# A 1024-token feed-forward as seven half-size block products instead of eight, with normalised tokens and gated activations kept in DRAM

## The chip, the cores and the metric

The program runs on the eight cores of one Trainium2 chip: every core works alone. A core has TensorE (PE, matrix products; PEld in the tables is its loading of stationary blocks), VectorE (DVE), ScalarE (ACT), GpSimd (POOL) and SyncE (SP, which here only issues DMAs). The metric is the device time of the slowest core in microseconds (us). Cores 0 to 3 are die 0, cores 4 to 7 die 1.

## The reference

One decoder layer on x of 1024 tokens and 1024 channels, in float32:

```python
x = x + 0.5 * swiglu(rms_norm(x, ffn1_norm[l]), ffn1_w_gate[l], ffn1_w_up[l], ffn1_w_down[l])
x = x + hybrid_mixer(rms_norm(x, mix_norm[l]), w_in[l], ...)
x = x + 0.5 * swiglu(rms_norm(x, ffn2_norm[l]), ffn2_w_gate[l], ffn2_w_up[l], ffn2_w_down[l])
return rms_norm(x, final_norm)
...
def swiglu(h, w_gate, w_up, w_down):
    return (jax.nn.silu(h @ w_gate) * (h @ w_up)) @ w_down
```

D_FF is 2816. Each core delivers 128 tokens of the output.

## The kernel before

A core computes the first feed-forward for a whole window of 1024 tokens (the mixer needs all of them), the mixer's projections and recurrence, and the second feed-forward for its own 128 tokens only. Channels lie on partitions: `x[:, d, :]` is channel block d (128 channels) by 1024 tokens.

Every fp32 product is made of three. An operand a is split into a_hi (ACT rounds it to fp32r) and a_lo = a - a_hi (DVE), and a product is hi*hi + hi*lo + lo*hi, each a matmul of a 128x128 stationary block against 512 tokens.

The weights come as a stream of 128x1024 tiles ("units", 512 KB): SP loads unit n (`load_unit`), ACT makes `w_hi` (`split_hi`), DVE makes `w_lo` (`split_lo`), PE waits for it (`ready`). Of the first feed-forward's 66 units, 22 are blocks of w_gate, 22 of w_up and 22 of w_down. `pe_ffn` runs over the 22 column blocks f: gate product, up product (`products`, 8 channel blocks x 3 x 2 token halves = 48 matmuls each), and half a pair's down product (`pe_down`, 48 matmuls), whose result DVE adds into x at once (`dve_xadd`). RMSNorm's factor rstd is a number per token, so it is applied after the products (`dve_gs`, `dve_us` multiply by `rstd_b`); the products start as soon as the first channel block of x, times the gain, has been split, and the sum of squares is gathered meanwhile (ACT squares, POOL adds into `sqacc`).

Behind the last pair the same norm is made for the mixer, channel block by channel block (`act_norm_hi`, `dve_norm_tile`, POOL again), and `pe_project` starts with the gate rows (U_GATES, 32 matmuls), U_KM (48) and, between them, the transposes of the statistics. Each engine runs its own program in order; only semaphores tie them. A waiting instruction holds all that stands behind it on its engine, and SP's waits hold every later DMA.

## Time and profile before

| | us |
|---|---|
| median of 3 runs | 1124.11 (1123.42 to 1231.19) |
| span of the profiled execution (core 1, the slowest) | 1132.0 |
| first matmul of the feed-forward | 8.98 |
| last matmul of the feed-forward's last down product ends, gate rows start | 740.66 |
| first U_QM matmul | 765.60 |

The page is of one execution on core 1. "L525" is a line of the kernel; a group is all instructions of a line with the same tiles; "idle before" is the engine's idle time in front of them and what ended it. The windows give each engine's busy time in a stretch, the clock granted to TensorE as a share of full speed, the share of the DMA engines' time in use, and GB/s. The share PE 97% counts pipelined matmuls whose ends are modelled, so the spacing of starts is read instead.

### The profile page before, as it was taken

The page shows a single profiled execution, that of the slowest core. Times are in us where ns is not written, and L with a number is a line of the kernel's source. Part 1 is how long each engine was busy: PE and PEld are TensorE (multiplying, and loading weights), DVE is VectorE, ACT ScalarE, POOL GpSimd, SP SyncE. Part 2 cuts the span into 40 slices and gives each one's busy share as a digit, 9 for nine tenths or more (in the row PEclk, how much of TensorE's full clock was granted, in tenths as well). Part 3 has the DMA queues.
Part 4 walks back from the last instruction along what each step waited for, and adds up shares of the span by engine and source line. Part 5 has one row for each costly group of instructions (what it writes and reads, how often), then busy time and mean ns, then how long its engine had stood idle before and what let it go on. Part 6 is the DMA issues. An engine that isn't in the chain of part 4 may idle for free. (4 is left out here: it accounts for less than half of the span.)

```text
span 1132.0 us, 12146 instructions; the slowest of 8 cores (1116.6 to 1132.0 us)
## 1 busy us (share of the span) xinstructions
PE 1103.6 (97%) x4982; PEld 911.2 (80%) x4982; DVE 626.9 (55%) x699; ACT 395.9 (35%) x495; POOL 61.4 (5%) x33
## 2 busy tenths in 40 slices
PE   5999999999999999999999999989999999999997
PEld 3788888888888888888888888768878888888885
DVE  5644444333444433344444333888996566789885
ACT  6321111111111111111111111456665556778763
POOL 4200000000000000000000000240030000200000
PEclk9999999999999999999999999999999999888887
DMA  9121110111111111111110111052333346999992
GB/s 254 57 75 38 56 53 22 56 56 56 53 40 56 31 44 56 56 56 38 56 56 19 56 56 56 19 149 75 117 96 113 103 118 177 306 328 325 332 323 80
DMA packets 33183, 116.54 MB, mean 103 GB/s; under 512 B 3944, under 2 KB 4712, under 8 KB 33128
## 3 DMA queue, kind: packets, MB, share of 16 engines
q1 hardware_dynamic: 33128, 115.76, 32.9%
q8 instruction: 40, 0.66, 0.2%
q14 instruction: 15, 0.12, 0.0%
HBM read 115.22 MB, written 0.52 MB: 102 GB/s over the span
## 5 line engine op out<-in xcount | busy, mean ns | idle before, releaser
L525 PE MATMUL ps<-ra,w_hi 128*128 128x512 f32 x1504 | 405.4, 391 | 16.7 <-DVE ra L2053 9.0
L525 PEld LDWEIGHTS ps<-ra,w_hi 128*128 128x128 f32 x1504 | 281.9, 188 | 79.1 <-issue 10.6
L525 PE MATMUL ps<-ra,w_lo 128*128 128x512 f32 x752 | 232.2, 390 | 0.0
L525 PEld LDWEIGHTS ps<-ra,w_lo 128*128 128x128 f32 x752 | 141.4, 188 | 29.6
L502 DVE TENSOR_TENSOR w_lo<-w_raw,w_hi 128x1024 fp32r<-128x1024 f32 x107 | 134.0, 1271 | 56.4 <-ACT w_hi L475 56.2
L757 DVE SCALAR_TENSOR_TENSOR x<-ps,x 128x1024 f32<-128x1024 f32 x88 | 107.7, 1224 | 76.0 <-PE ps L660 76.0
L475 ACT CAST w_hi<-w_raw 128x1024 fp32r<-128x1024 f32 x108 | 112.3, 1045 | 89.4 <-PE ps L660 76.5
L709 ACT CAST h_hi<-t_b 128x1024 fp32r<-128x1024 f32 x22 | 23.1, 1050 | 260.9 <-DVE t_b L745 260.9
L660 PE MATMUL ps<-h_hi,w_hi 128*128 128x512 f32 x352 | 108.7, 390 | 0.8 <-DVE x L757 0.8
L763 DVE TENSOR_TENSOR t_a<-ps,rstd_b 128x1024 f32<-128x1024 f32 x22 | 26.9, 1224 | 148.5 <-PE ps L525 145.2
L660 PE MATMUL ps<-h_lo,w_hi 128*128 128x512 f32 x352 | 108.4, 389 | 0.0
L660 PE MATMUL ps<-h_hi,w_lo 128*128 128x512 f32 x352 | 108.4, 389 | 0.0
L705 ACT ACTIVATE t_a<-t_a 128x1024 f32<-128x1024 f32 x22 | 23.3, 1060 | 219.8 <-DVE t_a L763 219.8
L740 DVE TENSOR_TENSOR t_b<-ps,rstd_b 128x1024 f32<-128x1024 f32 x22 | 26.9, 1224 | 128.3 <-PE ps L525 128.3
L660 PEld LDWEIGHTS ps<-h_hi,w_hi 128*128 128x128 f32 x352 | 65.8, 188 | 15.5 <-DVE x L757 2.0
L660 PEld LDWEIGHTS ps<-h_lo,w_hi 128*128 128x128 f32 x352 | 66.1, 188 | 13.8
L660 PEld LDWEIGHTS ps<-h_hi,w_lo 128*128 128x128 f32 x352 | 66.1, 188 | 13.8
L646 POOL TENSOR_TENSOR sqacc<-sqacc,sq 128x1024 f32<-128x1024 f32 x8 | 22.6, 2827 | 707.1 <-ACT sq L588 706.7
L600 DVE SCALAR_TENSOR_TENSOR ra<-x,col,ra 128x1024 fp32r<-128x1024 f32 (+1 forms) x16 | 37.9, 2394 | 4.0 <-ACT ra L577 4.0
L502 DVE TENSOR_TENSOR w_lo_late<-w_raw_late,w_hi_late 128x1024 fp32r<-128x1024 f32 x25 | 29.4, 1218 | 0.2 <-ACT w_hi_late L475 0.2
L749 DVE TENSOR_TENSOR h_lo<-t_b,h_hi 128x1024 fp32r<-128x1024 f32 x22 | 26.8, 1217 | 2.2 <-ACT h_hi L709 2.2
L745 DVE TENSOR_TENSOR t_b<-t_b,t_a 128x1024 f32<-128x1024 f32 x22 | 26.8, 1217 | 0.2
(391 smaller groups left out, 1325.5 us busy)
## 6 DMA issues: line engine op xcount, KB each, us to landing
w_raw<-w_stream SPq DMA_DIRECT2D x128, 512.0 KB, 4.1
w_raw_last<-w_stream SPq DMA_DIRECT2D x38, 512.0 KB, 15.2
w_raw_late<-w_stream SPq DMA_DIRECT2D x28, 512.0 KB, 15.7
x<-x_t SPq DMA_DIRECT2D x7, 512.0 KB, 13.1
w_raw_keys<-w_stream SPq DMA_DIRECT2D x7, 512.0 KB, 4.3
w_raw_mid<-w_stream SPq DMA_DIRECT2D x6, 512.0 KB, 5.3
...
```

Of the source, the lines that this page charges most:

```text
L475: nc.scalar.copy(w_hi[slot(n)][:], w_raw[raw(n)][:]).then_inc(s_whi, 1)
L502: nc.vector.tensor_tensor(w_lo[slot(n)][:], w_raw[raw(n)][:], w_hi[slot(n)][:].bitcast(F32), ALU.subtract).then_inc(s_wlo, 1)
L525: mm = nc.tensor.matmul(o, wt[slot(n)][:, w], a[:, k, t], start=(k == 0 and i == 0), stop=(k == KT - 1 and i == 2))
L600: nc.vector.scalar_tensor_tensor(ra_lo[:, d, tokens], x[:, d, tokens], col[:, g:g + 1], ra_hi[:, d, tokens].bitcast(F32), ALU.mult, ALU.su ...
L660: mm = nc.tensor.matmul(d_ps[:, t * HALF:(t + 1) * HALF], wt[slot(n)][:, w], h[:, 2 * par + j, t * HALF:(t + 1) * HALF], start=(j == 0 and ...
L705: nc.scalar.activation(t_a[:], t_a[:], ACT.Silu).then_inc(s_silu, 1)
L709: nc.scalar.copy(h_hi[:, f % 4, :], t_b[:]).then_inc(s_hhi, 1)
L740: nc.vector.tensor_tensor(t_b[:], src[:], rstd_b[:], ALU.mult).then_inc(s_us, 1)
L745: nc.vector.tensor_tensor(t_b[:], t_b[:], t_a[:], ALU.mult).then_inc(s_h, 1)
L749: nc.vector.tensor_tensor(h_lo[:, f % 4, :], t_b[:], h_hi[:, f % 4, :].bitcast(F32), ALU.subtract).then_inc(s_hlo, 1)
L757: nc.vector.scalar_tensor_tensor(x[:, d, :], ps[2 + d % 2][:], 0.5, x[:, d, :], ALU.mult, ALU.add).then_inc(s_xadd, 1)
L763: nc.vector.tensor_tensor(t_a[:], src[:], rstd_b[:], ALU.mult).then_inc(s_gs, 1)
```

## The change

It replaces the first feed-forward. Tokens (2 halves), input channels (2 halves) and output columns are taken as 2x2 blocks of a matrix product, and a product of 2x2 blocks is made by seven block products instead of eight, in the variant with the fewest sums.

Up side: x is first normalised (scaled by rstd and gain) and kept as four quarters `xs`; seven right operands `b_op` are made once from sums of quarters (`dve_x_t`, T1 to T4), each split. For each of the 11 pairs of column blocks, four raw quarter tiles (gate and up side by side) are loaded, DVE makes four sums in place (S1 to S4), and PE runs seven units of 24 matmuls, 77 units in all, in the order 1, 2, 6, 5, 7, 3, 4. A unit accumulates in PSUM onto an earlier one (6, 7 and 4 on `chain(p)`, 3 on ps2), and ACT copies the intermediate value out between (`act_m1_out`, `act_m6_out`, `act_m5_out`), DVE adds (`dve_c11`, `dve_c22`, `dve_c12`). Then Silu, multiply, four sums for the down side (t1 to t4), and the seven operands of the pair are split and written to DRAM (`hidden_d`, 512 KB each, 77 stores).

Down side: seven products in the order 4, 5, 7, 6, 1, 3, 2, each 6 units (5 of 24 matmuls over two pairs, one of 12), each pair's operand read back from DRAM into one of 8 tiles `hid_in`; weights in four quarters `raw_a` to `raw_d`, with sums between them; DVE adds each product into one, two or four quarters of x. x itself is loaded again for this (two DMAs of 2 MB), since its place held the quarters and the stores.

The join: the upper half of the channels (d 4 to 7) is final one product earlier, so its norm is made during the last product, and `pe_project` runs gates(4..7), U_KM(4..7), gates(0..3), U_KM(0..3).

The rest of the program is the same.

```diff
+C_GAIN = 0
+C_EPS = 3 * KT
+C_BI = C_EPS + 1
+C_BF = C_BI + 1
+C_CONV = C_BF + 1
+N_COLS = C_CONV + 5 * 2 * MH
+KH = KT // 2
+PAIR_ORDER = (1, 2, 6, 5, 7, 3, 4)
+SEQ = ([(0, 1), (0, 2), (1, 1), (1, 2)] + [(p, j) for p in range(2) for j in PAIR_ORDER[2:]]
+       + [(p, j) for p in range(2, PAIRS) for j in PAIR_ORDER])
...
+        def dve_s1(dve, p):
+            raw_landed(dve, p, 3)
+            raw_landed(dve, p, 4)
+            before = raw_at[p, 5][1]
+            if before is not None:
+                dve.wait_ge(s_wlo, before + 1)
+            nc.vector.tensor_tensor(raw_tile(p, 5)[:], raw_tile(p, 3)[:], raw_tile(p, 4)[:],
+                                    ALU.add).then_inc(f["w_sum"], 1)
+        def dve_s4(dve, p):
+            dve.wait_ge(*sum_done(p, S2))
+            dve.wait_ge(*low_done(p, 2))
+            nc.vector.tensor_tensor(raw_tile(p, 2)[:], raw_tile(p, 2)[:], raw_tile(p, 1)[:],
+                                    ALU.subtract).then_inc(f["w_sum"], 1)
...
+        def act_m1_out(act, p):
+            act.wait_ge(s_unit, UNIT_OF[p, 1] + 1)
+            if p > 0:
+                act.wait_ge(*made(p - 1, "t1"))
+                act.wait_ge(f["store_lo"], store_of(p - 1, 1) + 1)
+            nc.scalar.copy(gu11[:], two(chain(p))).then_inc(f["out"], 1)
+        def dve_c22(dve, p):
+            dve.wait_ge(*taken(p, "m5"))
+            dve.wait_ge(s_unit, UNIT_OF[p, 7] + 1)
+            nc.vector.tensor_tensor(gu22[:], gu22[:], two(chain(p)), ALU.add).then_inc(f["c"], 1)
...
+        def dve_store(dve, p, j):
+            k = store_of(p, j)
+            dve.wait_ge(f["store_hi"], k + 1)
+            s = store[k % STORE_SLOTS]
+            nc.vector.tensor_tensor(s[:, 1, :], hidden_of[j][0], s[:, 0, :].bitcast(F32),
+                                    ALU.subtract).then_inc(f["store_lo"], 1)
...
+        def dve_scale(dve, q):
+            dve.wait_ge(s_rbc, q % 2 + 1)
+            for k in range(KH):
+                if k % 2 == 0:
+                    x_landed(dve, q, k // 2)
+                    dve.wait_ge(s_sq, 4 * (q % 2) + 2 * (q // 2) + k // 2 + 1)
+                g = KH * (q // 2) + k
+                nc.vector.scalar_tensor_tensor(xs[q][:, k, :], xs[q][:, k, :], col[:, g:g + 1], spread_out(q % 2),
+                                               ALU.mult, ALU.mult).then_inc(f["scaled"], 1)
...
+        def up_product(pe, n):
+            p, j = SEQ[n]
+            out_t = {2: ps[1], 5: ps[2], 3: ps[2]}.get(j) or chain(p)
+            opens = j in (1, 2, 5)
+            w = slice(0, P)
+            for k in range(KH):
+                for g in range(2):
+                    w = slice(g * HALF + k * P, g * HALF + (k + 1) * P)
+                    for i, (wt, hl) in enumerate(((w_hi, 0), (w_hi, 1), (w_lo, 0))):
+                        mm = nc.tensor.matmul(out_t[:, g * HALF:(g + 1) * HALF], wt[n % SLOTS][:, w],
+                                              b_op[j][:, hl, k, :], start=(opens and k == 0 and i == 0),
+                                              stop=(k == KH - 1 and i == 2), skip_group_check=True)
+            mm.then_inc(s_unit, 1)
+        def pe_up(pe):
+            pe_sums(pe, 0)
+            pe_rstd(pe, 0)
+            pe_sums(pe, 1)
+            for n in range(UP_UNITS):
+                p, j = SEQ[n]
+                if p == 0:
+                    pe.wait_ge(f["b_lo"], 2 * (PAIR_ORDER.index(j) + 1))
+                pe.wait_ge(s_wlo, n + 1)
+                if j == 1 and p >= 2:
+                    pe.wait_ge(*made(p - 2, "h21"))
+                if j == 2 and p >= 1:
+                    pe.wait_ge(*made(p - 1, "c11"))
+                if j == 6:
+                    pe.wait_ge(*taken(p, "m1"))
+                if j == 5 and p >= 1:
+                    pe.wait_ge(*made(p - 1, "c12"))
+                if j == 7:
+                    pe.wait_ge(*taken(p, "m6"))
+                if j == 3:
+                    pe.wait_ge(*taken(p, "m5"))
+                if j == 4:
+                    pe.wait_ge(*made(p, "c22"))
+                up_product(pe, n)
+                if n == 0:
+                    pe_rstd(pe, 1)
+        def act_up(act):
+            act.wait_ge(s_ones, 1)
+            nc.scalar.activation(one["turn2"][:], ones[:], ACT.Sqrt)
+            act.wait_ge(s_const, 16)
+            for q, c in ((0, 0), (0, 1), (2, 0), (2, 1)):
+                act_squares(act, q, c)
+            window_hi(act, 0)
+            act_root(act, 0)
+            for q in (1, 3):
+                for c in range(2):
+                    act_squares(act, q, c)
+                    act_right(act, {1: 1, 3: 2}[q], c)
+                if q == 1:
+                    window_hi(act, 1)
+            act_root(act, 1)
+            nc.scalar.activation(one["turn2"][:], ones[:], ACT.Silu)
+            for n in range(UP_UNITS):
...
+        def dve_up(dve):
+            nc.vector.memset(ones[:], 1.0).then_inc(s_ones, 1)
+            dve.wait_ge(s_const, 16)
+            dve_rstd(dve, 0)
+            dve_scale(dve, 0)
+            window_lo(dve, 0)
+            dve_right(dve, 1)
+            dve_scale(dve, 2)
+            window_lo(dve, 1)
+            dve_right(dve, 2)
+            for n in range(UP_UNITS):
+                p, j = SEQ[n]
+                if n == 0:
+                    window_lo(dve, n + 2)
+                    dve_rstd(dve, 1)
+                    dve_scale(dve, 1)
+                    dve_scale(dve, 3)
+                    dve_x_t(dve, 1)
+                    dve_x_t(dve, 2)
+                elif n == 1:
+                    dve_s1(dve, 0)
+                    dve_s3(dve, 0)
+                    window_lo(dve, n + 2)
+                    dve_s2(dve, 0)
+                    dve_right(dve, 6)
+                elif n == 2:
+                    window_lo(dve, n + 2)
+                    dve_right(dve, 5)
+                elif n == 3:
+                    window_lo(dve, n + 2)
+                    dve_x_t(dve, 3)
+                    dve_right(dve, 7)
+                else:
+                    dve_tail(dve, n)
+                    if j == 6:
+                        dve_c11(dve, p)
+                    if j == 3:
+                        dve_c22(dve, p)
+                    if j == 4:
+                        dve_c12(dve, p)
+                    window_lo(dve, n + 2)
+                    dve_tail_stores(dve, n)
+                    if j == 6:
+                        dve_s4(dve, p)
+                        dve_h(dve, p, "11")
+                        if p == 0:
+                            dve_right(dve, 3)
+                    if j == 5:
+                        if p == 0:
+                            dve_x_t(dve, 4)
+                            dve_right(dve, 4)
+                        dve_store(dve, p, 1)
+                    if j == 7 and p + 1 < PAIRS:
+                        dve_s1(dve, p + 1)
+                        dve_s3(dve, p + 1)
+                        if p == 0:
+                            dve_s2(dve, 1)
+                    if j == 3:
+                        dve_h(dve, p, "22")
+                        dve_store(dve, p, 3)
+                    if j == 4:
+                        if 0 < p < PAIRS - 1:
+                            dve_s2(dve, p + 1)
+                        dve_h(dve, p, "12")
+                        dve_t1(dve, p)
+                    if n >= UP_UNITS - 2:
+                        dve_down_sum(dve, n + 3)
+        def pe_down(pe):
+            for n in range(UP_UNITS, ALL_UNITS):
+                i, u = divmod(n - UP_UNITS, DOWN_GROUPS)
+                if u == 0:
+                    if i == 0:
+                        pe.wait_ge(*made(PAIRS - 1, "c12"))
+                        pe.wait_ge(*made(PAIRS - 2, "h21"))
+                    elif i == 1:
+                        pe.wait_ge(*made(PAIRS - 1, "c11"))
+                        pe.wait_ge(*made(PAIRS - 1, "h21"))
+                    else:
+                        pe.wait_ge(s_xadd, XADDS[i - 2])
+                pe.wait_ge(s_wlo, n + 1)
+                for p in range(2 * u, min(2 * u + 2, PAIRS)):
+                    k = hidden_index(i, p)
+                    pe.wait_ge(s_hid[k % HIDDEN_SLOTS], 16 * (k // HIDDEN_SLOTS + 2))
+                    h = hid_in[k % HIDDEN_SLOTS]
+                    for m in range(KH):
+                        w = slice(p % 2 * HALF + m * P, p % 2 * HALF + (m + 1) * P)
+                        for a, (wt, hl) in enumerate(((w_hi, 0), (w_hi, 1), (w_lo, 0))):
+                            mm = nc.tensor.matmul(down_out(i, m), wt[n % SLOTS][:, w], h[:, hl, :],
+                                                  start=(p == 0 and a == 0), stop=(p == PAIRS - 1 and a == 2),
+                                                  skip_group_check=True)
+                    mm.then_inc(s_unit, 1)
+        def dve_adds(dve, i, m):
+            j = DOWN_ORDER[i]
+            lo, hi = slice(0, HALF), slice(HALF, S)
+            if m == 0:
+                dve.wait_ge(s_unit, UP_UNITS + PAIRS * (i + 1))
+                if i > 0:
+                    dve.wait_ge(s_xadd, XADDS[i - 1])
+                if j == 4:
+                    dve.wait_ge(s_residual[1], 16)
+                if j == 5:
+                    dve.wait_ge(s_residual[0], 16)
+            top, bottom = x[:, m, :], x[:, KH + m, :]
+            if j == 4:
+                dve_add(dve, bottom[:, lo], i, m, False)
+            if j in (5, 6, 3):
+                dve_add(dve, top[:, hi], i, m, False)
+            if j == 5:
+                dve_add(dve, bottom[:, hi], i, m, False)
+            if j == 1:
+                dve_add(dve, top, i, m, True)
+            if j in (7, 6, 1):
+                dve_add(dve, bottom, i, m, True)
+            if j == 2:
+                dve_add(dve, top[:, lo], i, m, False)
+        def act_down(act):
+            for n in range(UP_UNITS, ALL_UNITS):
+                i, u = divmod(n - UP_UNITS, DOWN_GROUPS)
+                act_tail(act, n)
+                window_hi(act, n + 2)
+                act_tail_stores(act, n)
+                act_tail_last(act, n)
+                if DOWN_ORDER[i] == 3 and u < KH:
+                    act_norm(act, KH + u)
+            split_hi(act, U_GATES)
+            for d in range(KH):
+                act_norm(act, d)
+            split_hi(act, U_KM)
+        def sp_hidden(sp, k):
+            if k >= PAIRS * len(DOWN_ORDER):
+                return
+            i, p = divmod(k, PAIRS)
+            if k >= HIDDEN_SLOTS:
+                sp.wait_ge(s_unit, UP_UNITS + k - HIDDEN_SLOTS + 1)
+            elif k < 2:
+                sp.wait_ge(*done(UNIT_OF[PAIRS - 1, 6]))
+            elif k == 2:
+                sp.wait_ge(*done(UNIT_OF[PAIRS - 1, 7]))
+            elif k < 5:
+                sp.wait_ge(*done(UNIT_OF[PAIRS - 1, 3]))
+            else:
+                sp.wait_ge(s_wlo, UP_UNITS)
+            stored = store_of(p, DOWN_ORDER[i])
+            sp.wait_ge(s_store[stored % STORE_SLOTS], 16 * (stored // STORE_SLOTS + 1))
+            sp.dma_start(hid_in[k % HIDDEN_SLOTS][:].rearrange("p a t -> p (a t)").bitcast(F32),
+                         hidden_d[DOWN_ORDER[i] - 1, p]).then_inc(s_hid[k % HIDDEN_SLOTS], 16)
+        def sp_residual(sp, r):
+            if r == 1:
+                waits = range(2, STORE_SLOTS)
+            else:
+                waits = range(2)
+                sp.wait_ge(*made(PAIRS - 1, "t4"))
+                sp.wait_ge(f["store_lo"], len(STORE_ORDER) * PAIRS)
+            for i in waits:
+                sp.wait_ge(s_store[i], 16 * stores_of(i))
+            sp.dma_start(x[:, KH * r:KH * (r + 1), :], x_t[:, KH * r:KH * (r + 1), :]).then_inc(s_residual[r], 16)
+        def sp_down(sp):
+            residual_at = {3: 1, 7: 0}
+            nxt = 6
+            for n in range(UP_UNITS, ALL_UNITS):
+                v = n - UP_UNITS
+                if v < 3:
+                    sp_down_raw(sp, 1, 3 + v)
+                sp_tail(sp, n)
+                if 4 <= v < 4 + DOWN_GROUPS:
+                    sp_down_raw(sp, 2, v - 4)
+                if 22 <= v < 22 + DOWN_GROUPS:
+                    sp_down_raw(sp, 3, v - 22)
+                if v in residual_at:
+                    sp_residual(sp, residual_at[v])
+                ahead = min(v + 4, ALL_UNITS - UP_UNITS - 1)
+                i, u = divmod(ahead, DOWN_GROUPS)
+                end = PAIRS * i + min(2 * u + 2, PAIRS)
+                while nxt < end:
+                    sp_hidden(sp, nxt)
+                    nxt += 1
```

SP's rows at the start of the down side (the names: `raw_b`, `raw_c` are weight quarters, `hid_in` the tiles read back, `store_...` the last operands of pair 10 written, x 128x4096 half of x loaded again). Before there is nothing of this kind, only a weight tile for each unit, in a row of alike rows:

```order
L463 DMA w_raw_57<-w_stream 128x1024
L463 DMA w_raw_58<-w_stream 128x1024
L463 DMA w_raw_59<-w_stream 128x1024
L463 DMA w_raw_60<-w_stream 128x1024
L463 DMA w_raw_57<-w_stream 128x1024
```

And now, from the store of operand 6 of pair 10 to the seventeenth read back:

```order
L1272 DMA hidden_d<-store_130 128x1024
L1272 DMA hidden_d<-store_131 128x1024
L1272 DMA hidden_d<-store_132 128x1024
L1501 DMA hid_in_169<-hidden_d 128x1024
L1483 DMA raw_b_154<-down_stream 128x512
L1501 DMA hid_in_170<-hidden_d 128x1024
L1501 DMA hid_in_171<-hidden_d 128x1024
L1538 DMA x<-x_t 128x4096
L1501 DMA hid_in_172<-hidden_d 128x1024
L1501 DMA hid_in_173<-hidden_d 128x1024
L1483 DMA raw_c_155<-down_stream 128x1024
L1501 DMA hid_in_174<-hidden_d 128x1024
```

The read of pair 10's operand 4 (hid_in_169, the first) stands right behind the store of the same data, and the load of half of x ahead of the reads that PE wants next.

PE's first rows, before (61, 62 are w_hi, 64, 65 w_lo of units 0 and 1):

```order
L525 MATMUL ps<-ra,w_hi_61 128x512 x2
L525 MATMUL ps<-ra,w_lo_64 128x512
L525 MATMUL ps<-ra,w_hi_61 128x512 x2
L525 MATMUL ps<-ra,w_lo_64 128x512
L525 MATMUL ps<-ra,w_hi_62 128x512 x4
```

and now (sq_of are the squares of a token half, 119 the first and 120 the second):

```order
L1027 MATMUL ps<-ones,sq_of_119 128x1 x32
L1035 MATMUL ps<-ident,rstd_0_143 128x128 x4
L1027 MATMUL ps<-ones,sq_of_120 128x1 x32
L1118 MATMUL ps<-b_op_112,w_hi_58 128x512 x2
L1118 MATMUL ps<-b_op_112,w_lo_61 128x512
```

The sums of squares of both halves stand ahead of the first product.

## Rows read from the trace of the kernel before

**Rows 1.** The page: busy time of PE over the span, and GB/s in 40 slices
```profile
PE 1103.6 (97%) x4982; PEld 911.2 (80%) x4982; DVE 626.9 (55%) x699; ACT 395.9 (35%) x495; POOL 61.4 (5%) x33
...
GB/s 254 57 75 38 56 53 22 56 56 56 53 40 56 31 44 56 56 56 38 56 56 19 56 56 56 19 149 75 117 96 113 103 118 177 306 328 325 332 323 80
```
**Rows 2.** The cores: span and mean granted clock of core 1
```profile
core 1: 1132.0 us, clock 0.971
```
**Rows 3.** Windows, core 1: PE, PEld, DVE, ACT, POOL busy (count), clock, DMA share, GB/s
```profile
100.00:400.00 300.00, 300.00 (x1325) 248.41 (x1324) 118.72 (x100) 45.44 (x45) 0.00 (x0) 1.00 0.17 51
```
**Rows 4.** The page's groups: line, engine, tiles, count | busy, mean ns | idle before
```profile
L525 PE MATMUL ps<-ra,w_hi 128*128 128x512 f32 x1504 | 405.4, 391 | 16.7 <-DVE ra L2053 9.0
...
L525 PE MATMUL ps<-ra,w_lo 128*128 128x512 f32 x752 | 232.2, 390 | 0.0
...
L660 PE MATMUL ps<-h_hi,w_hi 128*128 128x512 f32 x352 | 108.7, 390 | 0.8 <-DVE x L757 0.8
L763 DVE TENSOR_TENSOR t_a<-ps,rstd_b 128x1024 f32<-128x1024 f32 x22 | 26.9, 1224 | 148.5 <-PE ps L525 145.2
```
**Rows 5.** Timeline, core 1, PE: start, length, line [idle before], around the feed-forward's end
```profile
740.66 5.60 PE L820 MATMUL ps<-ra,w_hi 128*128 128x512 f32 x24
746.87 2.39 PE L820 MATMUL ps<-ra,w_hi 128*128 128x512 f32 x8 [0.61 <-DVE ra L600]
751.38 1.20 PE L525 MATMUL ps<-ra,w_hi 128*128 128x512 f32 x4 [2.12 <-DVE w_lo L502]
...
765.60 0.28 PE L845 MATMUL ps<-ra,w_hi_mid 128*128 128x264 f32 x1
```
**Rows 6.** Timeline: DVE's two splits in a row, ACT's root, the chain to rstd
```profile
424.81 2.35 DVE L502 TENSOR_TENSOR w_lo<-w_raw,w_hi 128x1024 fp32r<-128x1024 f32 x2
...
758.17 0.30 ACT L592 ACTIVATE root<-ssum,col 128x8 f32<-128x8 f32 x1 [4.38 <-DVE ssum L635]
...
759.45 0.17 DVE L615 TENSOR_TENSOR rstd_c<-rstd_c,ssv 128x8 f32<-128x8 f32 x1
```
**Rows 7.** Groups by form: half-width DVE work, and ACT's full-width split and square
```profile
L475 ACT CAST w_hi<-w_raw 128x1024 fp32r<-128x1024 f32 x108 | 112.3, 1045 | 89.4 <-PE ps L660 76.5 <-PE ps L525 12.1 <-PE ps L547 0.5
...
L588 ACT ACTIVATE sq<-x 128x1024 f32<-128x1024 f32 x8 | 8.4, 1048 | 1.2 <-POOL sqacc L646 1.2
...
L1148 DVE TENSOR_TENSOR sm<-sm,rd 128x512 f32<-128x512 f32 x8 | 5.5, 692 | 0.3
...
L1924 DVE SCALAR_TENSOR_TENSOR hid<-ps,rstd,sil 128x512 f32<-128x512 f32 x5 | 3.8, 751 | 9.0 <-ACT sil L1792 9.0
```
**Rows 8.** Windows of the first microseconds, core 1
```profile
2.00:4.00 2.00, 0.00 (x0) 0.00 (x0) 0.00 (x0) 0.22 (x2) 0.00 (x0) 1.00 0.85 159
8.00:10.00 2.00, 1.02 (x3) 0.83 (x3) 0.93 (x2) 0.77 (x2) 0.00 (x0) 1.00 0.96 207
12.00:14.00 2.00, 2.00 (x7) 1.23 (x5) 1.28 (x2) 2.00 (x3) 0.00 (x0) 1.00 1.07 336
```
**Rows 9.** The page's DMA issues: KB each, median us from issue to landing
```profile
w_raw<-w_stream SPq DMA_DIRECT2D x128, 512.0 KB, 4.1
```
**Rows 10.** Windows late in the span, core 1
```profile
930.00:960.00 30.00, 30.00 (x189) 26.50 (x189) 20.33 (x32) 20.79 (x35) 2.39 (x1) 1.00 0.58 169
...
985.00:1006.00 21.00, 21.00 (x84) 17.45 (x83) 19.21 (x20) 15.36 (x16) 0.00 (x0) 0.81 0.99 323
```
**Rows 11.** The same window, core 2
```profile
985.00:1006.00 21.00, 20.29 (x91) 16.09 (x92) 20.79 (x22) 16.16 (x18) 0.00 (x0) 1.00 1.00 330
```
**Rows 12.** Timeline, core 1, PE: two shapes of matmul rows at clock 0.81
```profile
989.10 0.70 PE L538 MATMUL ps<-w_lo,own_hi 128*128 128x512 f32 x2
989.63 0.43 PE L547 MATMUL ps<-w_hi_late,hm_hi 128*128 128x512 f32 x1
989.89 0.43 PE L547 MATMUL ps<-w_hi_late,hm_lo 128*128 128x512 f32 x1
```
**Rows 13.** Timeline, core 1, DVE: a split while POOL adds squares
```profile
726.73 3.06 DVE L600 SCALAR_TENSOR_TENSOR ra<-x,col,ra 128x1024 fp32r<-128x1024 f32 x1
```

972 lines of the change are left out of this document (649 added, 323 removed).

## The prediction

> **What bounds the kernel now.** I read the page's busy shares first: PE is at 97%, every other engine at 55% or less, and outside the last fifth and the first slice the core moves some 20 to 150 GB/s [rows 1]. The profiled core 1 is the slowest, 1132.0 us [rows 2]. The windows show the feed-forward as one dense stream at full granted clock: 1325 matmuls in 300 us, 0.2264 us from start to start, with DMA at 0.17 [rows 3]. (The mean of 390 ns of one matmul is a pipelined length; spacing is what counts.) The groups give the counts: 2256 matmuls at L525 on these tiles, of which 144 are three units of the mixer's keys, so 2112, and 3 x 352 = 1056 at L660: 3168 in the feed-forward [rows 4]. At 0.2264 they need 717.3 us, and the gate rows behind them start at 740.66 [rows 5]: all that start, waits and slow ends cost is 23.4 us. So nothing but fewer matmuls, or less of those 23.4 us, can shorten this part.
>
> **Removed.** The up side has 77 units of 24 matmuls, 1848, the down side 7 x 11 x 12 = 924: 2772 in place of 3168, 396 fewer. At 0.2264 that is **-89.7 us**. It holds if the spacing stays. The new code changes the stationary block at two of three matmuls, the old one at every second or fourth. The row for a shape that changes it each time: at granted clock 0.81 L547's start 0.26 apart, and L538's, two to a block, 0.53 for two [rows 12]. No difference, so I keep 0.2264; a loss of 10 ns each would be +28 us, which no row supports.
>
> **The front.** Before, PE starts after one block of x; now it needs the norm of all 8 blocks. The first token half is 2.1 MB in rows of 2 KB. Such mixed small rows moved at 159 to 207 GB/s, 4 KB rows at 336 [rows 8]: landing between 8 and 15 us, I take 13. Then one square (1.05), a weight split and the root on ACT (1.05 and 0.3), the chain of six small DVE operations (1.1) and two rounds of PE: 17.5. Four scalings of 128x512 out of PSUM at 0.75, back to back some 0.68 [rows 7], end at 20.3; w_lo 1.2 and two halves of the operand's low part 2.35 [rows 6] at 23.9; two scalings of the next quarter, 25.4. Only then can ACT make that operand's first half and reach the last square of the second token half: 27.5. PE's order has the sums of that half ahead of its first product, so the first product starts at 28.1, not at 24.
>
> While PE runs the first nine units of 5.43 us, DVE does the once-only work between the splits. I added its program row by row at 1.17 for a full tile, 0.62 for a half one (0.69 less overlap), 2.3 for a 128x2048 sum [rows 6, 7]. It makes PE wait four times: 1.0 for the second half's factor after product 1; 2.7 before unit 4, behind which stand 8 scalings, two big sums and S1, S3 (DVE 48.1, PE free at 45.4); 6.6 before unit (0,4), which needs `c22` (DVE comes to it at 81.9 behind the last operand and three sums for pair 1, PE is free at 75.4); 1.7 before unit (1,6), for ACT's copy held by t1. Sum 12.0. Start and waits are 40.1 against 23.4 before: **+16.7**. Bounds: 34 if x lands at 9 (+10), 46 if at 15 and every DVE row is at its full length (+23).
>
> **Steady up side.** In a pair (38.0 us of PE) DVE has 7 splits, 4 weight sums and 3 PSUM sums, 14 x 1.17 = 16.4, and 15 half-width operations, 9.3: 25.7 us, at most 4.7 in any unit of 5.43. ACT has some 17 us. Each hand-over (`m1`, `m6`, `m5` copied out, c22) has a unit of other work on PE beside it, 5.43 us against 1.05 to 2.4. Loads and stores are 11 x 0.524 MB in 38 us, 152 GB/s, landing in about 4.1 us [rows 9] where the tightest (quarter 4 to S1) has some 9. So 0, hidden by DVE's slack of 0.7 us in the fullest unit; were that gone, each microsecond by which DVE runs over 5.43 stands on PE's path.
>
> **The down side.** Its weight splits, sums and additions into x are at most 4.6 us a unit: hidden. The new thing is data: 77 reads of 0.524 MB, 7.1 MB of weights, 5 stores and 4.2 MB of x again, 53 MB beside 209 us of PE, most of it early. Pair 10's operand 4 is split some 11 us into the stage, its store queues behind earlier transfers and has landed at about 22; SP waits for that with its read, and the rest behind it in SP's order waits too. From 24 on there are 26.5 tiles of 0.524 MB up to the read for the 23rd half-unit, among them all of x and most of `raw_c`. A saturated core moves 323 to 330 GB/s [rows 10, 11]: 42.1 us, and with 2 us to land it is there at 68; PE wants it at 22 x 2.72 = 59.8. Behind this wait are only PE's products; afterwards reads fall to 213 GB/s and catch up. **+8**. Bounds: 0 if SP is released 8 us earlier, +13 at 300 GB/s.
>
> The Trainium skill (DMA: Bandwidth & Descriptors, Where 436 GB/s comes from) puts the limit of HBM for one core at about 358 GB/s. By that, an estimate, those tiles take 38.8 us and the wait is 4.5 instead of 8, the sum 1061. The rows of this trace stay under 340 with DMA share at 0.99 and above, so the trace decides.
>
> **The join.** Before, from 740.66 to 765.60, 24.9 us [rows 5], of which 2.12 is a wait for U_KM's w_lo. Now that w_lo stands on DVE behind four additions and four splits, each of them 2.3 to 3.1 us while POOL adds squares [rows 13], and on ACT behind four pairs of norm and square (8.6): ready 12.5 us after the last product, while PE has 16 gate matmuls, 3.6. It idles 9 us, then runs 20.7 of matmuls and transposes: 30. **+5**. Bounds +1 (splits at 1.2) to +8.
>
> **Sum.** -89.7 + 16.7 + 8 + 5 = -60. All of it lies before 700 us, where the profiled execution's clock is full, so it comes off the median as it comes off the profile: 1132.0 - 60 = 1072 in the profile's terms, and 1124.1 - 60 = **1064**.
>
> **Rivals.** (a) *The granted clock falls in the down side.* On core 1 it is 1.00 at DMA share 0.58 and 0.81 at 0.99; core 2 keeps 1.00 at the same share [rows 10, 11]. For it: the down side's first 65 us saturate DMA, with PE denser than late in the span. Against: most cores held 1.00. Spacing would be 0.262 [rows 12]; 209 us become 242, +33, less the 8 of waiting that it swallows: 1089. The Trainium skill (TensorE: Matmul & The Clock Gate, Seeing it yourself) tells of a grant of 13/16 under dense products on several cores of a die; by that rule the whole feed-forward would run so before and after, where this trace grants 1.00 for 700 us.
>
> (b) *The up side is not dense.* Pair 0's wait for c22, or a late quarter for S1, comes in each pair. Nothing in the counts asks for it, but a unit holds 4.7 us of DVE in 5.43, and one late release moves all behind it. At 3 us a pair: +33, 1097.
>
> (c) *The down side is bound by its reads, and the kernel is slower.* Each core reads back what it wrote. If these transfers moved like the first small rows, at 159 GB/s [rows 8], 53 MB take 335 us, +125 less the 8: 1181. It decides from 53 MB / (209 + 8 + 60) = 192 GB/s downward. Against it: 4 KB rows ran at 323 to 336. The seven-for-eight saving itself is in the instruction counts, so that the change does nothing is no case.
>
> **Chances.** The forecast, with its own range 1050 to 1079 from the bounds above: 0.70. (a) 0.13, (b) 0.12, (c) 0.05. The range of 1048 to 1098 takes in (a) and nearly all of (b). A measurement of this kernel can tell some 2% from no change: below 1101.6 is faster. The forecast, (a) and three quarters of (b) make 0.92; the rest of (b) and the mild part of (c) 0.04; slower 0.04.
>
> **What would show it.** First product at 28 and spacing 0.2264 in windows of the up side; PE's idle before L1118 some 12 us after the start, almost all in the first 90 us, most before (0,4); idle at the down product of some 8 us between 30 and 70 us into it, released by a DMA of `hid_in`; DMA share near 1 there; about 9 us of idle before U_KM. Wrong it is if PE waits in every pair, if the clock row of the down side reads 0.81, or if the idle goes on behind the third down product.

## The result, and the profile after

The changed kernel takes 1108.4 us (1108.0 to 1109.7), 0.987 of the time before (95% interval 0.985 to 0.988): 15 us faster, where 60 were forecast, and outside the range of 1048 to 1098. Each time given is the median of the executions in the faster of two states that the kernels show; the one execution of the changed kernel in the slower state took 1192.7 us. The 15 us are clear of the scatter, but the prediction had put the line for "faster" at 1101.6 us, 2% below the time before, and by that line this gain does not count as one. Its profiled execution took 1109.7 us, with a span of 1107.9 us on core 3, the slowest. The cores' spans are 1097.5 to 1107.9 us at a mean clock of 0.975 to 0.980. Before, core 3 had a span of 1122.7 us, so this core alone gives the same 15 us. It is the better one to compare with than core 1 of [rows 2], whose clock was 0.81 for a while late in the span [rows 10].

From the page of the changed kernel (columns as in [rows 1] and [rows 4]):
```profile
PE 1033.3 (93%) x4706; PEld 852.1 (77%) x4706; DVE 744.6 (67%) x910; ACT 508.9 (46%) x661; POOL 41.3 (4%) x26
...
L1118 PE MATMUL ps<-b_op,w_hi 128*128 128x512 f32 x1232 | 386.3, 395 | 22.7 <-DVE gu L877 17.6
...
L1386 PE MATMUL ps<-hid_in,w_hi 128*128 128x512 f32 x616 | 192.5, 394 | 9.3 <-DMA hid_in<-hidden_d 6.8
...
L620 PE MATMUL ps<-ra,w_hi 128*128 128x512 f32 x96 | 27.0, 405 | 12.8 <-DVE w_lo L597 12.8
...
L1027 PE MATMUL ps<-ones,sq_of 128*128 128x1 f32 x128 | 27.6, 351 | 8.8 <-ACT sq_of L1014 8.8
```
On core 3, before and after, PE's busy time fell from 1090.0 to 1033.3 us, by 57, and the span by 15. The right-hand column says where the rest went: 17.6 us behind a drain of VectorE, 12.8 behind one weight split, 6.8 behind reads. Windows of core 3 show that the middle of the up side is as dense as [rows 3], with 443 matmuls in 100 us, 0.2257 us each:
```profile
200.00:300.00 100.00, 100.00 (x443) 82.81 (x442) 67.15 (x74) 41.08 (x52) 0.00 (x0) 1.00 0.43 148
300.00:400.00 100.00, 100.00 (x443) 82.81 (x442) 66.65 (x76) 44.73 (x58) 0.00 (x0) 1.00 0.48 163
```
So the loss lies at the ends. The timeline of PE, with its main waits in brackets at the rows that end them:
```profile
8.50 13.78 PE L1027 MATMUL ps<-ones,sq_of 128*128 128x1 f32 x64 [8.50 <-ACT sq_of L1014]
23.86 1.09 PE L1035 MATMUL ps<-ident,rstd 128*128 128x128 f32 x4 [1.57 <-DVE rstd L704]
...
28.48 10.40 PE L1027 MATMUL ps<-ones,sq_of 128*128 128x1 f32 x48 [0.33 <-ACT sq_of L1014]
38.74 1.20 PE L1118 MATMUL ps<-b_op,w_hi 128*128 128x512 f32 x2
...
76.00 1.19 PE L1118 MATMUL ps<-b_op,w_hi 128*128 128x512 f32 x2 [17.63 <-DVE gu L877]
...
97.54 0.70 PE L1118 MATMUL ps<-b_op,w_hi 128*128 128x512 f32 x2 [2.25 <-ACT gu L865]
117.88 0.70 PE L1118 MATMUL ps<-b_op,w_hi 128*128 128x512 f32 x2 [2.10 <-ACT gu L855]
131.33 0.70 PE L1118 MATMUL ps<-b_op,w_hi 128*128 128x512 f32 x2 [0.67 <-ACT gu L865]
...
518.38 0.70 PE L1386 MATMUL ps<-hid_in,w_hi 128*128 128x512 f32 x2 [0.52 <-DMA hid_in<-hidden_d]
531.32 0.70 PE L1386 MATMUL ps<-hid_in,w_hi 128*128 128x512 f32 x2 [4.27 <-DMA hid_in<-hidden_d]
...
682.39 1.11 PE L1386 MATMUL ps<-hid_in,w_hi 128*128 128x512 f32 x2 [2.49 <-issue]
...
714.03 2.20 PE L1574 MATMUL ps<-ra,w_hi 128*128 128x512 f32 x9
...
730.65 2.08 PE L620 MATMUL ps<-ra,w_hi 128*128 128x512 f32 x4 [12.83 <-DVE w_lo L597]
```
"Issue" stands where the profile shows nothing that the engine waited for. Cut at the stages' ends (a stage ends at the start of its last matmul), core 3, against what the prediction's terms add up to:

| stage | forecast, us | measured, us | missed by |
|---|---|---|---|
| up side ends (28.1 + 1848 x 0.2264 + 12.0) | 458.5 | 490.3 | +31.8 |
| down side (209.2 + 8) | 217.2 | 223.7 | +6.5 |
| join, gate rows to the first product of 264 columns | 30 | 37.6 | +7.6 |

The join ends at 751.7, and before at 767.1 on this core: 15.4 us earlier, and the rest of the span is as long as before (356.2 and 355.6 us). The three misses, 45.9 us, are the whole error: 1108.4 is 44.4 above 1064, and core 3 of the kernel before ended its join 1.5 us later than core 1. The up side's 31.8 fall into three again: the first product starts at 38.7 and not at 28.1 (10.6); waits at L1118 are 22.7 and not 12.0 (10.7); and 38.7 + 418.4 + 22.7 is 479.8, not 490.3, so 10.5 us are neither matmuls nor waits.

### The profile page after: what moved, and what is told of

The parts are those of the page before. It is cut to its first block and busy times, and to the rows that moved or that the text cites. A ratio compares the mean times of both kernels' runs of the same rounds, so it can differ in the third digit from the quotient of the medians.

```text
span 1107.9 us, 12455 instructions; the slowest of 8 cores (1097.5 to 1107.9 us)
## 1 busy us (share of the span) xinstructions
PE 1033.3 (93%) x4706; PEld 852.1 (77%) x4706; DVE 744.6 (67%) x910; ACT 508.9 (46%) x661; POOL 41.3 (4%) x26
## 5 line engine op out<-in xcount | busy, mean ns | idle before, releaser
L1118 PE MATMUL ps<-b_op,w_hi 128*128 128x512 f32 x1232 | 386.3, 395 | 22.7 <-DVE gu L877 17.6
L1118 PEld LDWEIGHTS ps<-b_op,w_hi 128*128 128x128 f32 x1232 | 235.0, 191 | 73.4 <-issue 21.6
L1118 PE MATMUL ps<-b_op,w_lo 128*128 128x512 f32 x616 | 242.9, 394 | 0.0
L1386 PE MATMUL ps<-hid_in,w_hi 128*128 128x512 f32 x616 | 192.5, 394 | 9.3 <-DMA hid_in<-hidden_d 6.8
L1386 PEld LDWEIGHTS ps<-hid_in,w_hi 128*128 128x128 f32 x616 | 116.6, 190 | 35.9 <-issue 11.6
L1118 PEld LDWEIGHTS ps<-b_op,w_lo 128*128 128x128 f32 x616 | 117.6, 191 | 25.0
L1386 PE MATMUL ps<-hid_in,w_lo 128*128 128x512 f32 x308 | 121.0, 393 | 0.0
L809 DVE TENSOR_TENSOR w_lo<-w_raw,w_hi 128x1024 fp32r<-128x1024 f32 (+1 forms) x54 | 67.0, 1240 | 68.5 <-ACT w_hi L802 68.4
L597 DVE TENSOR_TENSOR w_lo<-w_raw,w_hi 128x1024 fp32r<-128x1024 f32 x43 | 57.7, 1347 | 14.3 <-ACT w_hi L585 13.6
L809 DVE TENSOR_TENSOR w_lo<-up_raw,w_hi 128x1024 fp32r<-128x1024 f32 x31 | 37.8, 1221 | 32.5 <-ACT w_hi L802 32.5
L585 ACT CAST w_hi<-w_raw 128x1024 fp32r<-128x1024 f32 x44 | 45.9, 1049 | 11.7 <-DMA w_raw<-w_stream 5.7
L802 ACT CAST w_hi<-raw_a 128x1024 fp32r<-128x1024 f32 x16 | 16.8, 1048 | 50.7 <-PE ps L1386 42.9
L620 PE MATMUL ps<-ra,w_hi 128*128 128x512 f32 x96 | 27.0, 405 | 12.8 <-DVE w_lo L597 12.8
L809 DVE TENSOR_TENSOR w_lo<-raw_a,w_hi 128x1024 fp32r<-128x1024 f32 x16 | 19.6, 1223 | 26.0 <-ACT w_hi L802 26.0
L1027 PE MATMUL ps<-ones,sq_of 128*128 128x1 f32 x128 | 27.6, 351 | 8.8 <-ACT sq_of L1014 8.8
```

Of the source, the lines that this page charges most:

```text
L585: nc.scalar.copy(w_hi[slot(n)][:], w_raw[raw(n)][:]).then_inc(s_whi, 1)
L597: nc.vector.tensor_tensor(w_lo[slot(n)][:], w_raw[raw(n)][:], w_hi[slot(n)][:].bitcast(F32), ALU.subtract).then_inc(s_wlo, 1)
L802: nc.scalar.copy(w_hi[n % SLOTS][:, 0:width], src[:, 0:width]).then_inc(s_whi, 1)
L809: nc.vector.tensor_tensor(w_lo[n % SLOTS][:, 0:width], src[:, 0:width], w_hi[n % SLOTS][:, 0:width].bitcast(F32), ALU.subtract).then_inc(s ...
L1027: mm = nc.tensor.matmul(sums_out(h)[:, t:t + 1], sq_of[h][:, k, t * P:(t + 1) * P], ones[:], start=(k == 0 and t == 0), stop=(k == KT - 1) ...
L1118: mm = nc.tensor.matmul(out_t[:, g * HALF:(g + 1) * HALF], wt[n % SLOTS][:, w], b_op[j][:, hl, k, :], start=(opens and k == 0 and i == 0), ...
```

## The experiments

Theory: (1) one drain in the wrong place of VectorE's program, (2) TensorE's own sums of squares, (3) slow starts after idle stretches, (4) the split for U_KM behind the norm, (5) too many bytes early in the down side. The rivals are that an edit only moves the wait, and for (5) that the order of transfers does it. The runs of the kernel before that stand beside these scatter more (1122 to 1135 us), so ratios have wide intervals; I compare the kernels' medians and, for a stage, the mean of its end or length over the eight cores. The changed kernel run a second time gave 1107.8 us. The traces of the two agree within a microsecond: up side's end 488.0 and 488.2, down side 222.4 and 221.7 (means), so a stage that differs by less shows nothing.

**The drain.** `c11(0)` frees the bank that pair 1's second product writes, and stands on VectorE behind three weight sums, splits and three operands. On DVE of the changed kernel the end of that stretch reads:
```profile
68.97 2.28 DVE L1078 TENSOR_TENSOR xs<-xs,xs 128x2048 f32<-128x2048 f32 x1
72.36 2.36 DVE L1103 TENSOR_TENSOR b_op<-xs,b_op 128x1024 fp32r<-128x1024 f32 x2 [1.11 <-ACT b_op L1096]
74.64 1.21 DVE L877 TENSOR_TENSOR gu<-gu,ps 128x1024 f32<-128x1024 f32 x1
```
```diff
                 elif n == 1:
+                    dve_c11(dve, 0)
                     dve_s1(dve, 0)
...
-                    if j == 6:
+                    if j == 6 and p > 0:
                         dve_c11(dve, p)
```


> One move: DVE makes c11 of pair 0 right after product (0,2), ahead of the sums S1 to S4 and the operands 6, 5 and 7, instead of behind them. Theory A (the 17.6 us idle ahead of unit (1,2) is a wait for c11 alone, by a place in DVE's order): that idle falls to some 4 us (the split w_lo of the unit is ready at 62.3), and since nothing else is late the gain is 13 us plus less of the half-clock restart: about 1094 us against 1109. Rival B (the first 100 us are bound by all of DVE's once-only work, c11 is only where it shows): the wait comes back at unit (0,4), whose c22 stands behind the same work, 5 to 7 us; gain 7 to 9 us, about 1101. Rival C (no gain): 1109.


Measured 1096.2 us; up side's end 477.6, 10.4 earlier. The 17.6 is gone, and PE waits 13.2 us there in all, where it had waited 22.7. The time lies between theory A's 1094 and B's 1101. A new wait did come, of 5.7 us, but on ScalarE's copy of product 6 and not where B had it. PE's waits, engine and line waited for, total, times, longest:
```profile
PE ps L1118 <- ACT gu L865: 7.5, 2, 5.7
PE ps L1118 <- DVE w_lo L809: 3.9, 1, 3.9
PE ps L1118 <- ACT gu L855: 1.8, 1, 1.8
```
Two further edits went after these: pair 1's three weight sums behind the drain `c22(0)`, the forecast's 6.6 us; and a copy of ScalarE moved ahead of casts.
```diff
                     if j == 3:
                         dve_c22(dve, p)
+                        if p == 0:
+                            dve_s1(dve, 1)
+                            dve_s3(dve, 1)
+                            dve_s2(dve, 1)
```
```diff
+                if j == 7 and p == 0:
+                    act_m5_out(act, p)
                 if 1 <= n <= 5:
                     for c in range(2):
                         act_right(act, PAIR_ORDER[n + 1], c)
```


> The kernel with pair 0's first bank drained earlier (1097 us), and in addition pair 1's three weight sums, which stand on VectorE ahead of the drain of pair 0's product 7 and wait there 4.9 us for their weights, are moved behind that drain. Forecast's step tested: 6.6 us of wait were priced before the unit that needs this bank. Theory A (no wait is left there once the chain is late; what holds TensorE then is ScalarE's copy of product 5, queued behind a cast that waits 5.2 us for an operand sum): 1094 to 1098 us, the 5.7 us wait on ScalarE's copy stays. Theory B (the drain holds it): 1088 to 1091 us.

> The earlier drain of pair 0's first bank (1097 us) and one more edit: ScalarE copies product 5's bank before, not behind, the cast that waits 5.2 us for an operand sum. Theory A (TensorE waits for that copy alone, 5.7 us plus a restart): the wait goes, end of the up side 479 to about 473, 1091 us. Theory B (VectorE's line of work is late by the same amount everywhere and the wait appears at the next unit): 1095 to 1097 us.


The first gave 1102.3 us, up side's end 481.1: 3.5 later than without it, and the 5.7 wait stayed (5.9), as theory A said of that wait, but the kernel is slower than A allowed. The second gave 1095.2 and changed nothing it was meant to (478.0). It had moved product 5's copy within a unit that has no casts, so there was nothing for it to pass. L865 is product 6's. The last run moved that one, in the best kernel (below, 1083.0 us):
```diff
+                if j == 5 and p == 0:
+                    act_m6_out(act, p)
                 if 1 <= n <= 5:
                     for c in range(2):
                         act_right(act, PAIR_ORDER[n + 1], c)
```


> The best kernel so far (1083.0 us), with the copy that TensorE really waits 5.7 us for moved. In the run meant to do this (1095.2 us) the wait stayed, at 6.9 us: its line is ScalarE's copy of product 6, not of product 5, and that copy stands behind the two casts of operand 4, which wait for VectorE's sum. Now product 6's copy of pair 0 goes ahead of those two casts. Theory A (the copy alone holds TensorE): the 5.7 us wait goes and with it about 2 us of slow start, up side 473.8 averaged over the cores before, now 466 to 468, 1076 us. Theory B (the operand itself is next and late by nearly as much): 470 to 473, 1080 to 1083 us.


It took 1086.6 us, up side's end 476.2 against 474.1: 2.1 us lost, where even theory B had 1 to 4 gained. PE, then DVE at that place:
```profile
83.84 0.69 PE L1124 MATMUL ps<-b_op,w_hi 128*128 128x512 f32 x2 [1.79 <-ACT gu L872]
94.87 1.19 PE L1124 MATMUL ps<-b_op,w_hi 128*128 128x512 f32 x2 [5.30 <-DVE gu L882]
```
```profile
89.78 1.23 DVE L818 TENSOR_TENSOR w_raw<-up_raw,w_raw 128x1024 f32<-128x1024 f32 x1 [5.27 <-issue]
...
92.37 1.22 DVE L830 TENSOR_TENSOR up_raw<-w_raw,up_raw 128x1024 f32<-128x1024 f32 x1
93.51 1.21 DVE L882 TENSOR_TENSOR gu<-gu,ps 128x1024 f32<-128x1024 f32 x1
```
L882 is `c22(0)`, behind exactly the three sums that the forecast had named, and the longer wait ahead of it had covered this one. But the sums are not what costs: they take 3.7 us, and VectorE stood idle for 5.27 us in front of the first, L818. That row names no cause; in the 1096.2 us kernel, where the same sum starts at 94.81, it reads [4.92 <-DMA w_raw<-up_stream]: the sum waits for pair 1's weights to land. The forecast had the place and no such wait in its price. Both edits at once, and an earlier load of these weights, were not tried.

**The sums of squares.** VectorE folds the eight squares of a block row to two before TensorE adds over partitions: 8 one-column matmuls a half, not 32.
```diff
-            for k in range(KT):
+            for k in range(2):
                 for t in range(4):
...
+            nc.vector.tensor_tensor(sq_of[h][:, 0:2, :], sq_of[h][:, 0:2, :], sq_of[h][:, 2 * i + 2:2 * i + 4, :],
+                                    ALU.add).then_inc(s_gain, 1)
```


> The sums of squares: DVE, idle at that time, first adds the four square tiles of a token half into one, so that PE has 8 matmuls of one column a half instead of 32; ACT makes the squares of the second half ahead of the operand copies. Theory A (the one-column fp32 matmuls cost 0.43 us each, two records of 0.215, and hold PE and with it the root): the first up product starts at 32 to 33 us instead of 38.7, scaling of the second half at about 41 instead of 47.5, and all later DVE work with it: 6 us, about 1103. Rival (the front waits for x to land or for DVE, not for the sums): first product earlier but the c11 wait grows by the same, 1109.


1105.1 us; PE of that kernel:
```profile
15.00 3.54 PE L1026 MATMUL ps<-ones,sq_of 128*128 128x1 f32 x16 [15.00 <-DVE sq_of L1034]
...
30.94 3.58 PE L1026 MATMUL ps<-ones,sq_of 128*128 128x1 f32 x16 [9.82 <-DVE sq_of L1034]
```
First product at 34.4, 4.3 earlier (theory A had 32 to 33); the sums now wait for the folds, 9.82 us for the second half's. The wait for the drain stays 17.6, so the rival is out, and the up side's end comes 3.1 earlier (mean 485.0). One of these matmuls is two records (x16 for 8), 0.44 us in all, as in the changed kernel, where 128 records cost 27.6 us.

**Slow starts.** 76 matmuls whose result nothing reads fill the 17.6 us wait.
```diff
+                if n == 3:
+                    for _ in range(76):
+                        nc.tensor.matmul(ps[2][:, 0:HALF], b_op[1][:, 0, 0, 0:P], b_op[1][:, 0, 0, :], start=True,
+                                         stop=True, skip_group_check=True)
```


> The changed kernel with 76 more matmuls of an operand by itself, into a bank that nothing uses then and whose result nothing reads, put into TensorE's 17.6 us wait before pair 1's second product. The wait ends when it did, for VectorE ends it. Theory A (after an idle stretch the matmuls start at half the granted clock, and that costs TensorE about 2.7 us at this place): the matmuls behind the filled wait are spaced 0.227 us from the start, the end of the up side is 2 to 3 us earlier, 1106 us. Theory B (the slow start comes from something else, operands or weights arriving): spacing 0.426 as before behind it, 1109 us.


The windows behind the wait, of the changed kernel and then of this one:
```profile
76.00:80.00 4.00, 4.00 (x10) 3.13 (x11) 0.00 (x0) 0.00 (x0) 0.00 (x0) 0.50 0.01 4
```
```profile
76.00:80.00 4.00, 3.59 (x17) 2.93 (x17) 0.32 (x1) 0.00 (x0) 0.00 (x0) 1.00 0.00 0
```
After 17.6 us idle the granted clock is 0.50, the lower of its two levels (1.2 of 2.4 GHz), and 10 matmuls start in 4 us; after the filled wait it is 1.00 and 17 start. The up side ends 1.9 us earlier (486.2), just short of theory A's 2 to 3. The kernel's time, 1108.9 us, is not shorter: what follows the down side took 393.3 us on the mean, against 392.0, and why is open. The kernel before, run beside this one, took 1126 us and not 1124, so part of it may be no effect of the edit. The slow start is shown in its stage and not in the total.

**The join.** U_KM's two splits go ahead of the norms and additions of blocks 0 to 3, on ScalarE and on VectorE.
```diff
             split_hi(act, U_GATES)
+            split_hi(act, U_KM)
             for d in range(KH):
                 act_norm(act, d)
-            split_hi(act, U_KM)
...
             split_gates_lo(dve)
+            split_lo(dve, U_KM)
             for d in range(KH):
                 dve_adds(dve, LAST_ADDED, d)
...
             dve_norm_tile(dve, KH - 1)
-            split_lo(dve, U_KM)
```


> The join: ACT and DVE split U_KM's weights ahead of the norm of channel blocks 0 to 3 instead of behind it. Theory A (the 12.8 us idle ahead of U_KM is only the place of this split): PE goes through gates(4..7) and U_KM(4..7) without the wait and idles some 3 us at gates(0..3), whose splits are slowed by POOL; gain 9 to 10 us, with the restart at half clock gone too: about 1099. Rival (the norm's chain of DVE and POOL sets the end of the join whatever stands first): idle moves to gates(0..3), gain 3 us or less, 1106.


1098.4 us; the 12.8 us wait is gone, and the second one, for `rstd_c`, grows from 2.1 to 4.3 us:
```profile
PE ps L663 <- DVE rstd_c L704: 4.3, 1, 4.3
```
Gate rows to the product of 264 columns take 29.8 us instead of 37.7, and what follows the down side is 10.8 us shorter on the mean (381.2 against 392.0).

**The down side.** First the bytes: only one of each four blocks of x is read back and GpSimd zeroes the rest, so three quarters of the residual are left out. The edit also moves the two loads, which now follow GpSimd's zeroing, from places 3 and 7 of SyncE's program to 5 and 8.
```diff
-            sp.dma_start(x[:, KH * r:KH * (r + 1), :], x_t[:, KH * r:KH * (r + 1), :]).then_inc(s_residual[r], 16)
+            sp.wait_ge(s_hgain, 2 - r)
+            sp.dma_start(x[:, KH * r:KH * r + 1, :], x_t[:, KH * r:KH * r + 1, :]).then_inc(s_residual[r], 16)
...
-            residual_at = {3: 1, 7: 0}
+            residual_at = {5: 1, 8: 0}
```


> The down side without three quarters of the reload of x: POOL fills x with zeros (so the residual is missing in most of x, a part of the computation is left out), and each of the two loads brings one channel block of four, 3.1 MB less. Theory A (the waits for hid_in of 6.8 us are DMA volume in the first 60 us of the down side): they are gone with the restarts they cause, 8 to 10 us, about 1100. Rival (they come from SP, held 13 us by the store of pair 10's operand 4): the wait just behind the hold stays, 2 us or less gained, about 1107.


1099.9 us, down side 214.1, 8.3 shorter; on the slowest core no read of a hidden block holds PE for more than 0.3 us. With two of four blocks, and the loads at the same later places:


> A measurement of what x's bytes cost: as the run that left out three of the four blocks of each half of x (GpSimd writes zeros there, so the residual is wrong; down side 214 us averaged over the cores against 222), now with two of four blocks read. If the waits go with bytes: half way, some 217 us and 1104 us. If a threshold decides (the queue is either full or not): 214 us or 222 us.


1099.9 us and 215.3: nearly all of the gain is there with 2.1 MB left out, so the cost does not go with the bytes one for one. How much of it comes from the later places of the loads and not from the bytes, these two runs do not say; a run with all of x at places 5 and 8 was not made. Then the same bytes moved otherwise: spread in eight transfers, with the held read of pair 10 behind two others; by quarters of x, 1 MB of them later; and that 1 MB later again. The first lines are the eight transfers, the next two the quarters.
```diff
-            residual_at = {3: 1, 7: 0}
+            residual_at = {3: [(1, 0)], 4: [(1, 1), (1, 2)], 5: [(1, 3)], 7: [(0, 0)], 8: [(0, 1)], 9: [(0, 2)], 10: [(0, 3)]}
...
+            residual_at = {3: 0, 7: 1, 13: 2}
...
+            residual_at = {3: 0, 7: 1, 20: 2}
```


> The changed kernel with the same bytes in the down side, moved differently: the read of pair 10 stands behind those of pairs 11 and 12 in SyncE's queue, and x comes back in eight transfers of one block, spread over eight places of SyncE's queue, instead of two of four blocks. Theory A (the 9 us that leaving x out gave back came from one large transfer standing in front of the reads of hidden blocks at one moment): waits for hidden blocks fall from 6.8 to under 2 us, down side 216 us, 1101 us. Theory B (the bytes themselves, at 330 GB/s in that stretch): down side 222 us, 1107 to 1109 us.

> The changed kernel with x brought back by when each quarter of it is added to: the quarter that product 4 adds to first (1 MB instead of 2), the two that product 5 adds to at the place of the second transfer (2 MB instead of 2), and the quarter that nothing adds to before product 1 some 55 us later, where the DMA share was 0.5 to 0.7. 27 us into the down side 1 MB less is wanted, and 54 us in again 1 MB less; at 330 GB/s that is 3 us of transfer. Theory A (bytes wanted before a date make the 9 us): waits in the down side fall from 8 to about 5 us, down side 219 instead of 222, 1104 us. Theory B (which bytes does not matter, the waits come from the held queue): 1107 to 1109 us.

> The kernel that brings x back by quarters (1107 us), with the last quarter, 1 MB, issued seven places later in SyncE's queue. There it had been issued inside the stretch in which the DMA share was 1.0; now it should land after 590 us, where the share was 0.6. Theory A (bytes in the stretch make the waits): the DMA share falls below 0.9 some 3 us earlier, waits in the down side 5 to 6 us on the slowest core instead of 8 to 10, 1104 us. Theory B (only leaving out most of x helps, because the two middle transfers at one place do the harm): 1107 us.


1107.1, 1107.0 and 1110.2 us (beside this last one the kernel before took 1126, not 1123), down sides 222.1, 221.6 and 222.4: no gain, the times of theory B each time. But the eight transfers did move the waits. PE's waits for reads fell from 6.1 to 2.2 us on the mean of the cores, and 3.4 us of waits for `w_lo` (L809) took their place, while VectorE on the slowest core waited 19.5 us for x. So the read waits do depend on the order, and theory B's reason is not shown by its time. The changed kernel's windows show how full that stretch is, 40 us at a DMA share of 0.99 to 1.00, and its waits show what opens it:
```profile
520.00:540.00 20.00, 15.73 (x62) 12.27 (x61) 6.98 (x9) 3.14 (x3) 0.00 (x0) 0.91 0.99 315
540.00:560.00 20.00, 18.00 (x79) 14.29 (x78) 9.89 (x10) 3.04 (x4) 0.00 (x0) 1.00 1.00 345
```
```profile
SPq L1500 <- DMA hidden_d<-store: 11.0, 1, 11.0
...
DVE x L1398 <- DMA x<-x_t: 5.9, 1, 5.9
```
The second row is VectorE waiting for x with weight splits queued behind it. So the next run took the eight transfers and moved both, each of them one place and the additions two units of 5.4 us later:
```diff
-                if i > 0 and u < KH:
-                    dve_adds(dve, i - 1, u)
+                late = 2 if i in (1, 2) else 0
+                if i > 0 and late <= u < KH + late:
+                    dve_adds(dve, i - 1, u - late)
```


> The changed kernel with x in eight transfers of one block as in the run that spread them (1107.5 us), each one place later in SyncE's queue, and with VectorE's adds of down products 4 and 5 to x two units (10.9 us) later in its program, so that it does not stand waiting for x with weight splits queued behind (5.9 us before). Theory A (what hurt was the date: reads of hidden blocks, x and the adds all fall in the 30 us after the held read): waits in the down side 3 to 5 us on the slowest core instead of 8 to 10, down side 217, 1103 us. Theory B (the bytes must pass in that stretch whatever the order): 1108 us.


1104.4 us, down side 219.1: 3.3 of the 8.3 us come back (2.6 against the changed kernel's second run), with all of x read. So the dates of x's transfers and additions count, together. That the bytes count too is argued from the full stretch; how the other 5 us divide between bytes and places is open.

**Together.** The first combination had the drain, the three sums, the folds, the U_KM splits, and x spread:


> All the edits together, none of which leaves anything out: the bank drain earlier, the three weight sums behind the drain, squares folded on VectorE ahead of TensorE's sums, the first key weight's split ahead of the norms, reads spread in the down side. If the parts add up (12 + 4 + 11 + 8 off 1109): 1074 us. If the parts overlap in the first 130 us, because VectorE's own line of work sets the pace there (folds add 6 x 1.2 us to it): 1082 us. Either beats both kernels.


1091.2 us, worse than either of its two forecasts: it holds the edit that cost 3.5 us, and its down side was 224.7 on the mean. Without that edit and with x by quarters:


> Together: both drains earlier, squares folded on VectorE, the first key weight's split ahead of the norms, and x brought back by quarters. None leaves anything out. If the parts add up: 1109 minus 12, 6, 4, 10 and 4 is 1073 us. If VectorE's folds eat part of the drains' gain, as they did in the kernel with all edits (1091): 1080 us.


1085.7 us (with the last quarter later 1087.5). With x and its additions as in the last down-side run:


> All the edits that gained, with x's transfers and the adds as in the kernel with later adds in place of the quarters (1085.7 us, ratio 0.964). Theory A: 1081 us, ratio 0.960. Theory B: 1086 us, 0.965.


1083.0 us, 0.962 of the time before (0.957 to 0.967): the best of these kernels, faster than both.

## Why the prediction was wrong

**Removed, and the spacing: right.** 2772 matmuls, at 0.2257 in the dense windows; the stationary block changed at two of three matmuls costs nothing that shows.

**Steady up side: right.** No wait between 131 and 490 us on core 3. Rival (b) did not occur, nor (a): the clock reads 1.00 there, and 0.91 in the down side only where PE had stood idle. Rival (c) neither.

**The first product: the step "one square ... and two rounds of PE: 17.5" failed.** x landed as assumed: on core 3 the last of the first half's squares was done at 13.5, and the sums had begun at 8.5. But I took 32 one-column matmuls as if their columns set their length, under 1 us together. They took 13.8 us a half, 0.43 each, and so ended at 22.3 and, for the second half, at 38.7. That is +10.6 us; the folded version gives 4.3 back.

**The waits: "2.7 before unit 4" failed.** I asked what VectorE must do for that unit's weights, and not which bank the unit writes. The bank is freed by `c11(0)`, whose place in VectorE's program is 15 us behind what I counted: 17.6. The forecast 6.6 before unit (0,4) did not appear; when the last run had moved the copy ahead of it, 5.3 us stood there, for weights that had not landed and not for VectorE's work. Waits +10.7. This step, the one before it and the term missing below make the up side's 31.8 us.

**No term for slow starts.** The first product, and the units behind each longer idle stretch of the front, began with matmuls spaced 0.43 instead of 0.23: 38.74 to 46.86 for a product of 5.43 us (2.7; TensorE had not been idle there but at its one-column sums), 3.0 more in the three units behind the 17.6 us wait, 1.9 in the next three, and 1.9 in the two after 117.88: 9.5 of the 10.5 us that are neither matmuls nor waits. The run with the filled wait shows one of them directly. The prediction's "40.1 against 23.4" compares unlike things: the old 23.4 us are 9.0 to the first matmul, 6.3 of waits and 8.1 of such slow spacing on core 1, and the new 40.1 hold start and waits alone. The join of the old kernel has one too, and not on every core: behind the same wait of 2.12 us for U_KM, four matmuls took 1.20 us on core 1 [rows 5] and 2.07 on core 3. The prediction read core 1 alone.

**The down side: mechanism right, +8 too small.** SyncE was held until 513.4, 22.9 us into the stage (forecast 24), DMA ran at 315 to 345 GB/s, and PE waited 6.8 us for reads where 8 were forecast. What was missed, 6.5 us, is 2.5 us of idle time put down to issue, whose cause is open, two slow starts of some 1.7 us behind the waits of 4.27 and 2.49 us, and 1.8 us in small gaps, less the 1.2 that the reads fell short of 8. Behind the waits of 0.52, 1.64 and 0.36 us the spacing stayed at 0.23. (The parts of the prediction's 53 MB add up to 54, which changes nothing.)

**The join: right place, "idles 9 us" mis-sized.** It was 12.8 us. The four splits took 1.3, 2.6, 3.0 and 3.0 us, none above the 2.3 to 3.1 of the prediction. But four splits at these prices, four additions of some 0.65 and the weight split at 1.2 make 13.0 to 16.2, and not its 12.5; and the weight split took 3.4. It was ready 16.6 us after the last product. On DVE of the changed kernel:
```profile
721.25 6.06 DVE L690 SCALAR_TENSOR_TENSOR ra<-x,col,ra 128x1024 fp32r<-128x1024 f32 x2
727.24 3.36 DVE L597 TENSOR_TENSOR w_lo<-w_raw,w_hi 128x1024 fp32r<-128x1024 f32 x1
```
So 3.8 of the stage's 7.6 us are this wait. A second one (2.06 for `rstd_c`) stood behind it, for which there was no term. The rest is PE's own work, 22.7 us where the prediction had 20.7: by [rows 5] the old join already held 22.2 (24.9 less waits of 2.12 and 0.61), and at 730.65 four matmuls took 2.08.

**The range** was made from the bounds of each term as I saw it. None covered a wait that I had not found, and the down side (14.5 us over its products) and the join (12.7 over the old one) lie beyond their own bounds of 13 and 8.
